# Own projections ahead of the values' projections in the last column group of a hybrid decoder step

### Which function is being tuned?

```python
h = _rmsnorm(x, lw['norm_pre_mix'])
u = h @ lw['w_in']
xl, gl, q, k, v = jnp.split(u, SPLITS, axis=-1)
# xl: causal convolution, two gates, a linear recurrence over the positions -> hs
lru_out = hs * jax.nn.gelu(gl)
# q, k: rotary; two softmaxes per head over all earlier keys
w = probs(q1, k1) - lam * probs(q2, k2)
o = jnp.einsum('bhqk,bkhe->bqhe', w, v)
mix = jnp.concatenate([lru_out, att_out], axis=-1) @ lw['w_out']
# then a gated feed-forward block, a gated layer input, norms and residuals
return x, k_new, v_new, new_conv, new_h
```

### What does the change do?

In the last group TensorE stops after job 7, makes the eight own projections, and only then the four values' projections. What the other engines do is put in that order: ScalarE and VectorE split chunks 12 to 19 from the end of job 4 on; the recurrence's square roots move behind job 7; the rotation of the last keys comes behind six of the eight chunk splits. SP fetches the first 1640 columns of head 0's values (four groups) into `values_T` while the own projections run, and ScalarE copies the last 408 columns from the fresh projection, so they aren't fetched. The masks' loads move behind the stores of values' blocks 0 and 1, since the masks now lie where the weights of these projections were kept. The stores of `k_own`, `conv_out` and `h_out` and the loads of chunks 20 to 22 come earlier in SP's order; three filler matmuls at the end of the own projections go. In attention, the fetch of a later head's values waits for its last store.

```diff
@@ build
+        k_of_last = N_KEPT * LAST + LC + HEADS
...
         v_f = room2("values_T", [P, SEQ])
+        mask = room2("mask", [P, TILES, SEQ])
         vv = room2("values", [P, KEYS, P])
-        mask = room2("mask", [P, TILES, SEQ])
@@ project, SP, after the loop over the groups (now over the first four)
-                sp.wait_ge(job_done, N_KEPT * GROUPS)
+                for n in range(N_KEPT + RAWS, N_KEPT + RAWS + 3):
+                    load_chunk(sp, n)
+                sp.wait_ge(evacuated, k_of_last)
+                sp.wait_ge(quot_ready, LC * GROUPS)
+                swap(k_swap, k_raw, swapped)
+                sp.wait_ge(v_out[0], 16 * LAST)
+                sp.dma_start(v_f[:, 0:LAST * G], io["vT"][0, :, 0:LAST * G]).then_inc(loaded["values"], 16)
+                for n in range(N_KEPT + RAWS + 3, C_OUT):
+                    load_chunk(sp, n)
+                sp.wait_ge(q_set, 1)
+                sp.wait_ge(own_taken, HEADS)
+                swap(q_swap, q_raw, q_swapped)
+                sp.wait_ge(k_ready, GROUPS)
+                sp.dma_start(io["kT"][:, :, LAST * G:].rearrange("h p t -> p h t"), k_raw[:]).then_inc(k_out, 16)
+                sp.dma_start(io["k_own"], k_raw[:, :, OWN_AT:]).then_inc(own_stores[0], 16)
+                load_chunk(sp, C_OUT)
                 sp.wait_ge(k_out, 16 * GROUPS)
                 for half in range(2):
...
+                for n in range(C_OUT + 1, C_OUT + RAWS):
                     load_chunk(sp, n)
...
+                for h in range(HEADS):
+                    sp.wait_ge(evacuated, k_of_last + h + 1)
+                    sp.dma_start(io["vT"][h, :, LAST * G:], v_stage[:, h]).then_inc(v_out[h], 16)
+                    sp.dma_start(io["v_own"][h], v_stage[:, h, OWN_AT:]).then_inc(own_stores[1], 16)
+                    if h < TILES:
+                        sp.dma_start(mask[:, h], io["mask"][:, h]).then_inc(loaded[f"mask_{h}"], 16)
@@ project, POOL
                 pool.wait_ge(own_taken, N_OWN)
+                pool.wait_ge(lru_done, GROUPS)
@@ project, ACT
-                        if j == (8 if g < LAST else 6):
+                        if j == 8 and g < LAST or j == 7 and g == LAST:
                             roots(g)
-                        if g == LAST and 8 <= j < 8 + SLOTS:
-                            split_hi(act, N_KEPT + j - 8)
+                        if g == LAST and 4 <= j < 4 + SLOTS:
+                            split_hi(act, N_KEPT + j - 4)
+                        if g == LAST and j == 7:
+                            break
...
                 A.activation(qq[:, 0], q_raw[:], ACT.Copy).then_inc(q_hi, 1)
+                for h in range(HEADS):
+                    evacuate(LAST, LC + HEADS + h)
+                    if h == 0:
+                        act.wait_ge(evacuated, k_of_last + 1)
+                        A.activation(v_f[:, LAST * G:], v_stage[:, 0, 0:SAMPLE], ACT.Copy).then_inc(loaded["values_tail"], 1)
+                    if h < 2:
+                        act.wait_ge(keys_in[h], 16)
+                        k = slice(HALF_KEYS * h, HALF_KEYS * h + HALF_KEYS)
+                        A.activation(kk[:, 0, k], k_f[:, k], ACT.Copy).then_inc(keys_split[0], 1)
@@ project, DVE
+                        if g == LAST and 4 <= j < 4 + SLOTS:
+                            split_lo(dve, N_KEPT + j - 4)
                         if j == 8:
                             states(g)
                         if j == (10 if g < LAST else 8):
+                            if g == LAST:
+                                split_lo(dve, N_KEPT + SLOTS)
+                                split_lo(dve, N_KEPT + SLOTS + 1)
                             rotate(g)
...
+                split_lo(dve, N_KEPT + SLOTS + 2)
+                split_lo(dve, N_KEPT + SLOTS + 3)
@@ project, PE, own projections and what follows
-                        pe.wait_ge(evacuated, N_KEPT * GROUPS + j - 3)
+                        pe.wait_ge(evacuated, k_of_last + j - 3)
...
-                keep_warm(nc, norm_ps[:, 0:G], ones[:], rope[:, 0], 3)
+                for j in range(LC + HEADS, N_KEPT):
+                    pe.wait_ge(own_taken, N_OWN - 3 + j - LC - HEADS)
+                    projection(LAST, j)
@@ attend
                 def load_v(h):
+                    sp.wait_ge(v_out[h], 16 * GROUPS)
...
+                        if h == 0:
+                            pe.wait_ge(loaded["values_tail"], 1)
                         turn(("v", h, part), v_f)
```

More of the change, by code:

```diff
@@ L340, in project @@
         swapped, sin_ready, k_ready = sem("k_swapped"), sem("k_sine_ready"), sem("k_rotated")
-        k_out, v_out = sem("k_stored"), [sem(f"v_stored_{n}") for n in range(HEADS)]
+        k_out = sem("k_stored")
         own_taken = sem("own_projection_taken")
@@ L390, in _ @@
                 sp.dma_start(ident[:], io["ident"]).then_inc(ident_in, 16)
-                for g in range(GROUPS):
+                for g in range(LAST):
                     sp.wait_ge(evacuated, N_KEPT * g + 8)
@@ L713, in _ @@
                         if j == (10 if g < LAST else 8):
+                            if g == LAST:
+                                split_lo(dve, N_KEPT + SLOTS)
+                                split_lo(dve, N_KEPT + SLOTS + 1)
                             rotate(g)
[L715 to L723 removed]
+                        if g == LAST and j == 8:
+                            break
+                split_lo(dve, N_KEPT + SLOTS + 2)
+                split_lo(dve, N_KEPT + SLOTS + 3)
                 own = slice(OWN_AT, G)
@@ L737, in _ @@
                 V.tensor_tensor(qq[:, 1], q_raw[:], qq[:, 0].bitcast(F32), ALU.subtract)
+                for half in range(2):
+                    dve.wait_ge(keys_split[0], half + 1)
+                    k = slice(HALF_KEYS * half, HALF_KEYS * half + HALF_KEYS)
+                    V.tensor_tensor(kk[:, 1, k], k_f[:, k], kk[:, 0, k].bitcast(F32), ALU.subtract).then_inc(keys_split[1], 1)
             @block.tensor
@@ L761, in _, with projection @@
                 ins.then_inc(ss_done, 1)
+                def projection(g, j):
+                    h, w = hT[g % 2], blocks(j)
+                    for q in range(4):
+                        if j == 0:
+                            pe.wait_ge(h_lo, 4 * g + q + 1)
+                        ins = products(nc, acc[j % 4][:, 0:G], QS, lambda k, part: w(QS * q + k, part), lambda k, part: h[:, part, QS * q + k],
+                                       q == 0, q == 3)
+                    ins.then_inc(job_done, 1)
                 for g in range(GROUPS):
-                    h = hT[g % 2]
-                    for j in range(N_KEPT):
-                        n = N_KEPT * g + j
+                    for j in range(N_KEPT if g < LAST else LC + HEADS):
                         if g == 0:
                             pe.wait_ge(w_lo, j + 1)
-                        wait_if_any(pe, evacuated, n - 3)
-                        w = blocks(j)
-                        for q in range(4):
-                            if j == 0:
-                                pe.wait_ge(h_lo, 4 * g + q + 1)
-                            ins = products(nc, acc[n % 4][:, 0:G], QS, lambda k, part: w(QS * q + k, part), lambda k, part: h[:, part, QS * q + k],
-                                           q == 0, q == 3)
-                        ins.then_inc(job_done, 1)
+                        wait_if_any(pe, evacuated, N_KEPT * g + j - 3)
+                        projection(g, j)
                         if 2 <= j < 2 + LC:
```

62 lines of the change are left out of this document (14 added, 48 removed).

### Where does the old version spend its time?

One profiled execution on the slowest core, in us unless ns is written; L12 is line 12 of the kernel. 1 busy time (PEld: TensorE's weight loads), 2 busy tenths in 40 slices (PEclk: granted clock), 3 DMA queues, 4 the chain that ended last, 5 costly groups with the idle time before them and its releaser, 6 DMA issues. The chain is left out here.

```text
span 813.8 us, 11295 instructions; the slowest of 8 cores (799.0 to 813.8 us)
## 1 busy us (share of the span) xinstructions
PE 729.7 (90%) x4552; PEld 676.8 (83%) x4552; DVE 503.0 (62%) x720; ACT 387.9 (48%) x581; POOL 35.9 (4%) x27
## 2 busy tenths in 40 slices
PE   3988899999999999966777999997999999999992
PEld 1878898998998999965556778896999999999892
DVE  4887747947957964517373686346666665544664
ACT  5586155356346334224435475453544444544562
POOL 0000000000000000003211120000100000000010
PEclk8999999999999999999558998899999999999997
DMA  7542470270170240796720211052455656565421
GB/s 208 130 129 61 63 206 0 55 143 1 52 146 1 45 71 8 103 221 169 247 103 1 104 67 64 2 163 83 125 179 183 185 182 184 182 187 183 149 78 52
DMA packets 32932, 91.88 MB, mean 113 GB/s; under 512 B 4656, under 2 KB 14128, under 8 KB 31728
## 3 DMA queue, kind: packets, MB, share of 16 engines
q1 hardware_dynamic: 32240, 89.06, 40.7%
q0 software_dynamic: 640, 2.10, 0.9%
HBM read 79.44 MB, written 10.53 MB: 111 GB/s over the span
## 5 line engine op out<-in xcount | busy, mean ns | idle before, releaser
L252 DVE TENSOR_TENSOR weights<-weights_raw,weights 128x1024 fp32r<-128x1024 f32 x96 | 118.3, 1235 | 134.4 <-ACT weights L247 134.1
L165 PE MATMUL acc<-normed,weights_kept 128*128 128x410 f32 x960 | 190.7, 358 | 5.3 <-DVE weights_kept L252 5.3
L165 PEld LDWEIGHTS acc<-normed,weights_kept 128*128 128x128 f32 x960 | 181.8, 191 | 11.9 <-DVE weights_kept L252 6.0
L165 PEld LDWEIGHTS own_acc<-normed_own,weights 128*128 128x128 f32 x1248 | 151.2, 191 | 5.7 <-issue 3.2
L165 PE MATMUL own_acc<-normed_own,weights 128*128 128x258 f32 x1248 | 152.3, 284 | 4.0 <-POOL normed_own L1334 2.3
L247 ACT ACTIVATE weights<-weights_raw 128x1024 fp32r<-128x1024 f32 x96 | 101.2, 1056 | 92.9 <-PE own_acc L165 59.4
L165 PE MATMUL acc<-normed,weights 128*128 128x410 f32 (+1 forms) x672 | 122.8, 344 | 15.9 <-DVE weights L252 9.3
L165 PEld LDWEIGHTS acc<-normed,weights 128*128 128x128 f32 x672 | 118.0, 198 | 19.6 <-DVE weights L252 10.4
L165 PE MATMUL own_acc<-feed_forward,weights 128*128 128x258 f32 x528 | 63.4, 282 | 0.0
L165 PEld LDWEIGHTS own_acc<-feed_forward,weights 128*128 128x128 f32 x528 | 63.3, 189 | 0.0
L1131 PE MATMUL scores_ps<-keys_split,queries 64*128 64x512 f32 x192 | 48.4, 501 | 12.4 <-DVE chunk_maxima L1002 9.8
(11 more groups left out here) (223 smaller groups left out, 763.3 us busy)
## 6 DMA issues: line engine op xcount, KB each, us to landing
weights_raw<-weights SPq DMA_DIRECT2D x104, 512.0 KB, 4.7
x<-x SPq DMA_DIRECT2D x20, 410.0 KB, 12.0
scratch_vT<-v_columns SPq DMA_DIRECT2D x20, 205.0 KB, 5.2
scratch_kT<-k_columns SPq DMA_DIRECT2D x5, 820.0 KB, 11.4
values_T<-scratch_vT SPq DMA_DIRECT2D x4, 1024.0 KB, 4.9
keys<-scratch_kT SPq DMA_DIRECT2D x3, 1024.0 KB, 7.1
rope_tables<-rope SPq DMA_DIRECT2D x5, 410.0 KB, 11.8
mask<-mask SPq DMA_DIRECT2D x2, 1024.0 KB, 14.2
```

What stands on the lines that cost most here:

```text
L165: ins = nc.tensor.matmul(out, lhs(k, a), rhs(k, b), start=first and k == 0 and i == 0, stop=last and k == n - 1 and i == 2)
L252: nc.vector.tensor_tensor(w[:, 1], raw[n % RAWS][:], w[:, 0].bitcast(F32), ALU.subtract).then_inc(w_lo, 1)
```

### How fast was the old version?

| | us |
|---|---|
| median of three runs | 817.4 (816.17 to 817.6) |
| the profiled execution's own time | 815.64 |
| its span on the slowest core (core 4) | 813.8 |
| spans of the eight cores | 799.0 to 813.8 |
| PE busy | 729.7 (90%) |
| DVE busy | 503.0 (62%) |
| ACT busy | 387.9 (48%) |

### What did the forecast say?

Head 1's keys, behind SP's stores, were taken to bound attention's start: landing at 399.8 plus 7.35 gives 407.2 against 413.67, 6.5 us earlier, so 817.4 - 6.5 = 810.9 us; range 803.0 to 817.0.

### What happened to the run time?

The changed kernel takes 809.92 us (median of 4 runs, 805.61 to 867.9) against 816.78 for the kernel before beside it; the ratio is 0.99, 95% interval 0.9851 to 0.9949. Runs in which some cores had a lower granted clock are not in the ratios (here the one of 867.9; without it the median is 808.33), and the first two sets of experiments, where cores 4 to 7 stood at 0.80 to 0.90 in every kernel, the one before too, are compared by cores 0 to 3 alone (0.92 to 0.97; one run of masks first with these low as well is left out).

What follows compares the result with a forecast made beforehand.

Steps and rivals of the forecast that it cites:

- what PE does: Last group: own projections follow job 7, value projections end at 367.5, scores start near 369.5, 11 us earlier than 380.56.
- the two waits of 2.3 us: Own projections 4 and 6 wait for remainders of chunks 16 and 18; any clock loss costs PE up to 3 us.
- the queue takes part of it back, and the first masked score waits for mask 0: SP's queue: head 1's keys, behind 2048 store rows, land at 399.8 against 402.8; mask 0 at about 375.3.
- the early fetch saves nothing by itself: Head 0's values: their fetch was already hidden by 16.6 us, so fetching early only takes 1.05 MB from the later queue.
- the price of a store row, 17.7 ns: SP's queue: cost per store row, taken from 334 to 369 us, charged for 2048 rows ahead of head 1's keys.
- the case that was called the likeliest: Main case: store rows at 15.5 to 20.1 ns, the kernel 2 to 11 us faster; chance 0.58.
- the rival with quick stores: SP's queue: at 13.3 ns a row head 1's keys land at 390.8, 15.5 us earlier finish, 801.9; chance 0.18.
- what follows the landing, 7.35 us: After head 1's keys land: second exponential, two splits, chunk 23's remainder and the maximum, up to unit 1's first exponential.
- the chain from mask 0: Start of attention: path through masks and PE from 375.3 reaches unit 1's maximum at 401.8 to 402, before the keys' path.
- the 6.5 us: Whole kernel: unit 1's first exponential, the finish line, starts at 407.2 instead of 413.67, and the end moves equally.
- Slow stores: SP's queue: at 22.3 ns a row head 1's keys land at 409.3, 3.0 us later finish, 820.4; chance 0.12.
- Nothing to measure: Whole time: rows at 20.1 to 21.6 ns give all of PE's 11 us back, difference under 1.6 us; chance 0.12.

Runs made afterwards that it cites:

- masks first: Changed kernel with each mask loaded ahead of its pair's value store and own-column stores behind head 1's keys and chunk 23; 801.79 us, 0.9831 of the kernel before.
- the first set's profile: Profile of the changed kernel run once more, nothing altered; 808.3 us against 816.2 for the kernel before, by the slowest of cores 0 to 3.
- the last set: Whole runs of the changed kernel and three variants, each against the same fourteen runs of the kernel before (815.77 us); the changed kernel took 809.08, ratio 0.9924.
- the kernel with fillers: Changed kernel with masks loaded earlier, own-column and value stores behind head 1's keys, head 0's last store dropped, eight filler matmuls in attention's first two units; 799.82 us, 0.9807.

### Why was the prediction right, and where it was not?

**Right: what PE does.** The profiled core came to the last group 3.2 us later than the one of before (first key block moved at 308.5, 305.3 before). With 3.2 taken off, the copy that follows the rotation ends at 341.9 (forecast 342.1 for the rotated keys), PE's projections at 367.3 (367.5), the first scores start at 369.3 (369.5). Of the two waits of 2.3 us one was 2.08, the other 0.73: behind the first the granted clock was 0.78 (338.4 to 345.7 us), two own projections took 7.44 us instead of 5.84, and the second wait was shorter by as much. In core 0 of the same profile the two projections took 6.01 us, and the waits are 2.08 and 2.15.

**Right: the queue takes part of it back, and the first masked score waits for mask 0.** The waits stand in the rows above (7.88 and 8.01 us). That the queue causes them was tested: with half of its store rows gone, or with masks ahead of the stores, the wait for mask 0 vanishes in all cores, the one for head 1's keys shrinks to at most 6.2 us without the stores and 2.2 with masks first, and the later cores gain 6 to 9 us. The cover for PE was seen in one core: 2.4 us of later scores moved its finish by 0.2.

**Right in the old order, not in the new: the early fetch saves nothing by itself.** Alone it gives 0.9989 with 1 inside the interval, which allows a gain of 2.7 us at most. But the 16.6 us of cover belong to the old order. In the new one a late fetch holds PE for 6 to 7 us in the later cores, and costs some 4 us of their stage and about 2.7 us in time.

**Mis-sized: the price of a store row, 17.7 ns.** From the key store's issue, 345.16, to head 1's keys, 395.47, it is 50.3 us. By the forecast's own terms, with 20.6 us for loads and the 0.9 from the store's issue to the start of the queue (342.1 to 343.0), (50.3 - 0.9 - 20.6) / 2048 is 14.1 ns; the later cores of three profiles give 13.1 to 15.7, and removing 1024 of the rows gave 9 to 13. That is nearer the quick end of 13.3 than the value taken (13.9, if that end too is counted from the key store's issue, at 283.78), and mostly outside the 15.5 to 20.1 of the case that was called the likeliest. With the 3.2 us off, the keys came at 392.3 instead of 399.8, ahead of the 394 that the prediction had named as a sign of cheaper stores. And one price for all cores was the deeper mistake: the earlier core of each pair in the profile after has its keys 38.1 to 41.9 us after the store. For those cores the rival with quick stores holds: in three of four the stage is 90.6 to 90.8, as with masks first, so PE and DVE set it. In the other two profiles of the changed kernel the earlier cores' keys came 41 to 48.5 us after the store and their stage was 91.5 to 93.8, so the queue held some of them too. I took 17.7 from a core that was the later of its pair, without looking at its neighbour. The same sum in windows of the kernel before, of core 4 up to where the queue runs empty (the share is 0.33 and 0.19 in the two us behind 367), and of its neighbour, core 5:

```profile
334.00:367.00 33.00, 25.03 (x174) 24.17 (x172) 6.51 (x6) 7.08 (x13) 0.00 (x0) 0.95 1.04 193
```

```profile
332.40:362.00 29.60, 23.12 (x174) 22.67 (x172) 6.53 (x6) 6.09 (x11) 0.00 (x0) 0.98 1.02 207
```

With the loads at 382 GB/s and the same 1280 rows they give 16.6 and 14.4 ns, so the trace of before could have shown a lower price. The rule that was set against the rows (3.9 us for the key store; the Trainium skill, DMA: Bandwidth & Descriptors, section "Anatomy of one DMA") is missed by the earlier cores as well, at 6.0 to 8.7 us in the profile after; the slower price was right in kind.

**Mis-sized: what follows the landing, 7.35 us.** It took 9.98 (395.47 to 405.45). The forecast had one remainder of a chunk there; both came behind the landing, 4.52 us in the row at 400.63, beside POOL's remainder of the keys (401.43, 2.64 us). That row has no wait: DVE's last masked score of unit 1 ended at 400.70 and the splits behind the keys at 400.41. So the chain from mask 0, which the forecast had 5 us ahead of the keys, ended as late as theirs. The finish, 402.2 with the 3.2 off, is near the forecast of that chain (401.8 to 402, from a first masked score at 375.3 that came at 374.0) and not at 407.2. In the first set's profile DVE did wait for the splits in cores 1 and 2, by 0.41 and 1.56 us: there the keys came last, by little.

**So the 6.5 us.** The stage of the slowest core went from 108.4 to 96.9, 11.4 us, not 6.5: the keys came 7.5 us ahead of the forecast, and 2.6 of that went into what follows them. The span fell by 7.3 (813.8 to 806.5), since this core began the stage 3.2 us later and needed 0.9 more behind it (401.1 us against 400.1). The nearness of 810.9 to 809.9 therefore owes something to chance. Over the cores the two profiles differ by 10.2 in the stage and 7.4 in span, while the runs of the last set differ by 5.2 in the mean of the cores. Two of the missing us lie in the choice of execution: the profiled one of before has a mean span of 809.4, its runs one of 807.4. The other 3 stay open: the start of the stage is 1.4 and 1.8 us later in two profiles of the changed kernel, but 0.1 in the third (cores 0 to 3) and 0.3 in the masks-first kernel, which has the same code up to there, so it can't be laid on the change.

**The rivals.** Slow stores (over 20.8 ns) are out: the slowest price shown is 15.7. Quick stores holds in most earlier cores, in the later ones by its price but not by its 15.5 us: the time fell into the likeliest case while the price fell mostly into the quick one. Nothing to measure is out by the interval.

### What carries over to other kernels?

When a change lets an engine arrive sooner, list what its next steps wait for by DMA, and look whether stores stand ahead of those loads: here PE's 11 us were lost in part to two loads behind 2048 short store rows, and putting the masks and the next keys ahead of stores that nothing waits for yet brought 7 us more. Look also whether what was hidden in the old order is still hidden in the new one, as the fetch of the values would not have been. Take a DMA's price from all cores of the trace, not from the slowest; here the slowest core of both profiles was the later of its pair. And compare a stage from a marker inside the core, over several cores and more than one profile, before its difference is given to a change.

### What did the runs show that was not expected?

- **One core of each pair is served later.** In the profile after, the 820 KB key store lands after 6.0, 8.7, 8.2 and 6.3 us in cores 1, 3, 4 and 6, and after 13.5, 13.3, 12.9 and 13.5 in their neighbours; before, the two kinds are 9.6 to 12.0 and 11.2 to 12.6, and the difference shows in head 1's keys, 389 to 393 against 401 to 404 us. Which of the two it is isn't fixed: 0, 2, 5, 7 here and 1, 3, 4, 7 before. The Trainium skill (Trainium Architecture — The Big Picture, section "What's actually on the chip") says that neighbouring cores share one HBM stack; the pairs of the rows agree with that, but no run here separates the stack from other things that a pair may share. When the stores were moved away (masks first), the difference in the stage was gone: 90.2 to 91.3 in all cores.
- **Eight fillers took the clock up where a shorter queue had not.** With the stores moved the granted clock of 368 to 396 us stood at 0.63 to 0.72 in all cores, and with the value stores last but no fillers at 0.68 to 0.75 (cores 0 to 3); with the fillers at 0.88 to 1.00. In core 0 of the kernel with fillers twelve score matmuls took 2.36 us and eight turns 1.09, where in the masks-first kernel's core 2 they took 4.07 and 1.97.
